# Expert rows added into per-token sums in DRAM by indirect stores, and the last tile's rows added from SBUF by one-hot products

## What was changed

- `y_d` gives way to `y_acc`, which has one row for each token behind 128 spare rows for empty slots, and is zeroed earlier. ScalarE multiplies each tile by its slot weights as it copies it out of PSUM, and GpSimd adds the rows into `y_acc` by an indirect DMA with addition. The weights come in slot order from one more product with the table. GpSimd issues the gather of a later tile ahead of the addition of this one.
- The last tile is not stored. VectorE weights it and scales it by each of the two gates, ScalarE and VectorE split it into high and low parts, and one-hot matrices `sel` bring its rows to their tokens in single-pass products.
- SyncE loads the five tiles of `y_acc` by plain DMAs once all additions have landed. TensorE sums the residual, the last tile's rows and the token sums of one tile in PSUM. Mean, variance and normalisation read PSUM directly.
- The filler products of line 1339 at the end, and those ahead of the first tile, are gone. A warming square root is put ahead of the last stage. Two of the five residual tiles are formed inside the first expert's step; the subtraction for the first rows is put ahead of one half of a weight split.

```diff
-        h2_d = nc.dram_tensor("h2_d", (T, D), F32, kind="Internal").ap()
-
-        y_d = nc.dram_tensor("y_d", ((SLOT_TILES + MAX_TILES) * P, D), F32, kind="Internal").ap()
+        h2_d = nc.dram_tensor("h2_d", (P + T, D), F32, kind="Internal").ap()
+
+        y_acc = nc.dram_tensor("y_acc", (P + T, D), F32, kind="Internal").ap()
...
+        yt = [zf[:, n:n + 1024] for n in (0, 2048, 4096, 6144, 29184)]
+        out = [zf[:, n:n + 1024] for n in (1024, 3072, 5120, 7168, 30208)]
...
-            sp.dma_start(y_d[E * P:SLOT_TILES * P, :].rearrange("(p r) (c n) -> p (r c) n", p=P, n=P),
-                         zeros[:, :].unsqueeze(1).to_broadcast([P, (SLOT_TILES - E) * KT, P])).then_inc(y_stored, 16)
+            sp.dma_start(y_acc[P:P + T, :].rearrange("(p r) (c n) -> p (r c) n", p=P, n=P),
+                         zeros[:, :].unsqueeze(1).to_broadcast([P, NT * KT, P])).then_inc(h2_stored, 16)
+            sp.dma_start(h2_d[0:P, :].rearrange("p (c n) -> p c n", n=P), zeros[:, :].unsqueeze(1).to_broadcast([P, KT, P])).then_inc(h2_stored, 16)
...
+            sp.wait_ge(all_added, 1)
+            for tt in range(NT):
+                sp.dma_start(yt[tt], y_acc[P + tt * P:P + (tt + 1) * P, :]).then_inc(yt_loaded[tt], 16)
...
+            def next_rows(j):
+                pool.wait_ge(hg_full, 16 * j)
+                pool.wait_ge(hg_turned, 2 * j)
+                gather(j)
+
+            def add_rows(m):
+                pool.wait_ge(y_stored, 16 * m + 16)
+                nc.gpsimd.tensor_copy(add_cell[:, :], slot_tok[:, bass.ds(m, 1)]).then_inc(add_cell_ready, 1)
+                pool.wait_ge(add_cell_ready, m + 1)
+                pool.wait_ge(y_out, 2 * m + 2)
+                pool.sem_inc(waited, 1)
+                nc.gpsimd.indirect_dma_start(y_acc, bass.IndirectOffsetOnAxis(ap=add_cell[:, :], axis=0), y_sb, None,
+                                             compute_op=ALU.add).then_inc(y_stored, 16)
...
+            for j in range(1, 3):
+                next_rows(j)
+            with pool.Fori(0, SLOT_TILES - 1) as m:
+                with pool.If(m < last_one):
+                    with pool.If(m + 2 < last_one):
+                        next_rows(m + 3)
+                    add_rows(m)
+            pool.wait_ge(y_stored, 16 * last_one + 16)
+            pool.sem_inc(all_added, 1)
...
-                A(y_sb[:, 0:512], bank[5][:, :], ACT.Copy).then_inc(y_out, 1)
-                A(y_sb[:, 512:D], bank[6][:, :], ACT.Copy).then_inc(y_out, 1)
-                act.wait_ge(y_out, 2 * n)
-                act.dma_start(y_d[bass.ds(P * n - P, P), :], y_sb).then_inc(y_stored, 16)
+                weight = slot_w[:, bass.ds(n - 1, 1)]
+                A(y_sb[:, 0:512], bank[5][:, :], ACT.Copy, scale=weight).then_inc(y_out, 1)
+                A(y_sb[:, 512:D], bank[6][:, :], ACT.Copy, scale=weight).then_inc(y_out, 1)
...
+            A(fin_sq[:, 0:1], eps_col[:, 0:1], ACT.Sqrt).then_inc(std_ready, 1)
+            act.wait_ge(std_ready, FIN_SEEN + 1)
+            act.wait_ge(d_lo, 2 * E)
             for n in range(2):
-                act.wait_ge(end_out, n + 1)
-                act.dma_start(y_d[bass.ds(P * last, P), n * 512:n * 512 + 512], y_end[:, n * 512:n * 512 + 512]).then_inc(y_stored, 16)
+                half = slice(n * 512, n * 512 + 512)
+                for kind in range(2):
+                    act.wait_ge(end_out, 2 * n + kind + 1)
+                    A(y_end_hl[kind][:, 0, half], y_end[kind][:, half], ACT.Copy).then_inc(end_hi, 1)
             for tt in range(NT):
-                y = yg[tt][0]
-                act.wait_ge(fin_in, tt + 1)
+                y = two_banks[(tt + 1) % 4][:, :]
+                act.wait_ge(fin_mm, tt + 1)
...
-            spin(18, 6)
+            pe.wait_ge(routing_in, 3)
+            for n in range(2 * NT):
+                last_w = MM(bank[6][:, 0:ROW_TILES], in_row_r[:, n, :].bitcast(F32), in_tile_w[:, n, :], start=(n == 0), stop=(n == 2 * NT - 1))
+            last_w.then_inc(slot_w_mm, 1)
...
-            pe.wait_ge(fin_diag, 2 * NT)
-            spin(44, 2)
-            for tt in range(NT):
-                pe.wait_ge(yg_loaded[tt], 32)
-                if tt >= 2:
-                    pe.wait_ge(fin_scaled, tt - 1)
+            pe.wait_ge(x1_ready, 2 * NT)
+
+            def residual(tt):
                 for n in range(2):
-                    for k in range(2):
-                        last = MM(bank[2 * (tt % 2) + n][:, :], fin_w[:, k * NT + tt, :], yg[tt][k][:, n * 512:(n + 1) * 512], start=(k == 0), stop=(k == 1))
-                    last.then_inc(fin_mm, 1)
+                    MM(two_banks[(tt + 1) % 4][:, n * 512:n * 512 + 512], ident[:, :], xr[:, tt, n * 512:n * 512 + 512], start=True, stop=False)
+
+            def end_rows(tt):
+                for n in range(2):
+                    for part in range(2):
+                        MM(two_banks[(tt + 1) % 4][:, n * 512:n * 512 + 512], sel[:, tt, :], y_end_hl[tt // NL][:, part, n * 512:n * 512 + 512], start=False, stop=False)
+
+            def token_rows(tt):
+                pe.wait_ge(fin_scaled, tt + 1)
+                for n in range(2):
+                    last = MM(two_banks[(tt + 1) % 4][:, n * 512:n * 512 + 512], ident[:, :], yt[tt][:, n * 512:n * 512 + 512], start=False, stop=True)
+                last.then_inc(fin_mm, 1)
+
+            residual(0)
+            pe.wait_ge(std_ready, FIN_SEEN + 1)
+            residual(1)
+            pe.wait_ge(end_lo, 3)
+            end_rows(0)
+            end_rows(1)
+            residual(2)
+            token_rows(0)
+            end_rows(2)
+            token_rows(1)
+            pe.wait_ge(end_lo, 4)
+            residual(3)
+            end_rows(3)
+            token_rows(2)
+            token_rows(3)
+            pe.wait_ge(fin_read, 1)
+            residual(4)
+            end_rows(4)
+            token_rows(4)
...
+                if first:
+                    residual_rows(range(3, NT))
...
-            for k in range(2):
-                for tt in range(NT):
-                    V.tensor_scalar(fin_w[:, k * NT + tt, :], ident[:, :], wtok[:, k, tt:tt + 1], None, ALU.mult).then_inc(fin_diag, 1)
+            dve.wait_ge(const_ready, 2)
+            then(V.tensor_copy(end_tok, slot_tok[:, bass.ds(last, 1)]))
+            then(V.tensor_copy(end_w, slot_w[:, bass.ds(last, 1)]))
+            for tt in range(NT):
+                V.tensor_scalar(sel[:, tt, :], sel_row, float(tt * P), end_tok, ALU.add, ALU.is_equal)
+            dve.wait_ge(rows2_loaded, 32)
             for n in range(2):
+                half = slice(n * 512, n * 512 + 512)
                 dve.wait_ge(down_mm, last + 1 + n)
-                V.tensor_copy(y_end[:, n * 512:n * 512 + 512], bank[n][:, :]).then_inc(end_out, 1)
-            dve.wait_ge(rows2_loaded, 64)
-
-            def combined(tt):
-
-                c = 0 if tt < NL else 1
-                y = yg[tt][0]
-                for n in range(2):
-                    half = slice(n * 512, (n + 1) * 512)
-                    dve.wait_ge(fin_mm, 2 * tt + n + 1)
-                    last = V.tensor_tensor(y[:, half], bank[2 * (tt % 2) + n][:, :], rows2[:, G2L + c, half], ALU.mult)
-                last.then_inc(fin_scaled, 1)
-                dve.wait_ge(fin_scaled, tt + 1)
-                V.tensor_tensor(y, y, xr[:, tt, :], ALU.add).then_inc(fin_in, 1)
-
-            combined(0)
+                for kind in range(2):
+                    V.scalar_tensor_tensor(out=y_end[kind][:, half], in0=bank[n][:, :], scalar=end_w, in1=rows2[:, G2L + kind, half], op0=ALU.mult, op1=ALU.mult).then_inc(end_out, 1)
+                for kind in range(2):
+                    dve.wait_ge(end_hi, 2 * n + kind + 1)
+                    V.tensor_tensor(y_end_hl[kind][:, 1, half], y_end[kind][:, half], y_end_hl[kind][:, 0, half].bitcast(F32), ALU.subtract).then_inc(end_lo, 1)
             for tt in range(NT):
-                if tt + 1 < NT:
-                    combined(tt + 1)
-                y, out = yg[tt]
-                dve.wait_ge(std_ready, FIN_SEEN + tt + 1)
+                dve.wait_ge(yt_loaded[tt], 32)
+                V.tensor_tensor(yt[tt], yt[tt], rows2[:, G2L if tt < NL else G2C, :], ALU.mult).then_inc(fin_scaled, 1)
+            dve.wait_ge(norm_rows_loaded, 48)
+            for tt in range(NT):
+                dve.wait_ge(std_ready, FIN_SEEN + tt + 2)
                 then(V.reciprocal(rstd[:, tt:tt + 1], rstd[:, tt:tt + 1]))
-                then(V.scalar_tensor_tensor(out=out, in0=y, scalar=fin_mean[:, tt:tt + 1], in1=rows2[:, LN2G, :], op0=ALU.add, op1=ALU.mult))
+                V.scalar_tensor_tensor(out=out[tt], in0=two_banks[(tt + 1) % 4][:, :], scalar=fin_mean[:, tt:tt + 1], in1=rows2[:, LN2G, :], op0=ALU.add, op1=ALU.mult).then_inc(fin_read, 1)
+                dve.wait_ge(fin_read, tt + 1)
                 for half in ((slice(0, D),) if tt < NT - 1 else (slice(0, 512), slice(512, D))):
```

(97 more changed lines are left out.)

## What the kernel has to compute

```python
def grouped_top2_moe(h, w_router, b_router, w_gate, w_up, w_down):
    ...
    y = jnp.zeros_like(h)
    for e in range(N_EXPERTS):
        a = jax.nn.silu(h @ w_gate[e]) * (h @ w_up[e])
        y = y + combine[..., e:e + 1] * (a @ w_down[e])
    return y
...
    h2 = x * (1 + scale2) + shift2
    y2 = grouped_top2_moe(h2, w_router, b_router, w_gate, w_up, w_down)
    x = layer_norm(ALPHA * x + gate2 * y2, ln2_g, ln2_b)
```

## Baseline

| what | value |
|---|---|
| median of 3 runs | 1127.66 us |
| time of the profiled execution | 1130.59 us |
| its span | 1128.3 us |
| granted TensorE clock, mean | 0.984 |
| TensorE busy | 1074.3 us (95%) |
| VectorE busy | 711.2 us (63%) |
| ScalarE busy | 478.4 us (42%) |
| the chain that ended last | PE 68%, DMA 11%, DVE 10%, ACT 4%, issue 4% |
| last of the down products ends | about 1080.3 us |
| the ten gathers from `y_d` are issued | 1085.0 to 1096.2 us |
| store of one tile into `y_d` | 17 times, 512 KB each, 11.6 us to landing in the stretch from 820 us |
| gather of one tile of `h2` | 13.5 us to landing in the same stretch |

### One profiled run, no edit

The page is one execution under the profiler, slowest core; times in us unless marked ns, Lnnn a source line. Parts: engine busy times, 40 slices in busy tenths (PEclk is TensorE's granted clock), DMA queues, the critical chain, the costliest instruction groups (busy, mean ns, idle before and its releaser), DMA issues.

```text
span 1128.3 us, 15870 instructions
## 1 busy us (share of the span) xinstructions
PE 1074.3 (95%) x6008; PEld 924.0 (82%) x6009; DVE 711.2 (63%) x1022; ACT 478.4 (42%) x594; POOL 85.6 (8%) x108
## 2 busy tenths in 40 slices
PE   6899999999999999999999999989999999999994
PEld 1688989999999997777889978877888888878771
DVE  5899885511222114477775566587468888888828
ACT  1632121113243223332542120415568888888805
POOL 3000000000000000000011200010011121212030
PEclk9999999999999999999999999699999999999997
DMA  8755622212222262305430081443499999999772
GB/s 352 308 193 218 220 98 76 78 38 94 76 75 76 74 205 94 103 19 129 151 149 1 1 317 56 187 160 154 191 384 388 394 413 415 395 406 396 303 261 115
DMA packets 43601, 218.87 MB, mean 194 GB/s; under 512 B 3705, under 2 KB 19301, under 8 KB 31385
## 3 DMA queue, kind: packets, MB, share of 16 engines
q1 hardware_dynamic: 35721, 191.66, 44.6%
q0 software_dynamic: 4512, 14.90, 3.8%
q10 hardware_dynamic: 3316, 11.58, 2.7%
HBM read 196.56 MB, written 21.57 MB: 193 GB/s over the span
## 4 chain that ended last, share of the span: by engine, by line
PE 68%; DMA 11%; DVE 10%; ACT 4%; issue 4%; SPq 1%; POOL 0%; ACTq 0%; DVEq 0%; POOLq 0%
PE bank L1005 18%; PE bank L1007 17%; PE bank L1006 17%; DMA z<-w_gate_rows 6%; DMA z<-h_d,a_col 3%; PE bank L1148 2%; PE bank L996 2%; DMA z<-x_cols 2%; PE bank L1162 2%; DVE g_hl L1898 2%; ACT g_hl L874 1%; PE bank L1164 1%; PE bank L1305 1%; PE bank L1065 1%; PE bank L1339 1%
## 5 line engine op out<-in xcount | busy, mean ns | idle before, releaser
L1005 PE MATMUL bank<-hT_hi,w_hl 128*128 128x320 f32 x704 | 218.5, 310 | 0.0
L1006 PE MATMUL bank<-hT_lo,w_hl 128*128 128x320 f32 x704 | 217.6, 309 | 0.0
L1007 PE MATMUL bank<-hT_hi,w_hl 128*128 128x320 f32 x704 | 217.5, 309 | 0.0
L1465 DVE TENSOR_TENSOR w_hl<-r,w_hl 128x1024 fp32r<-128x1024 f32 x52 | 63.2, 1222 | 138.6 <-ACT w_hl L691 138.6
L1005 PEld LDWEIGHTS bank<-hT_hi,w_hl 128*128 128x128 f32 x704 | 132.1, 188 | 6.1 <-issue 6.0
L1006 PEld LDWEIGHTS bank<-hT_lo,w_hl 128*128 128x128 f32 x704 | 132.1, 188 | 0.0
L1007 PEld LDWEIGHTS bank<-hT_hi,w_hl 128*128 128x128 f32 x704 | 132.1, 188 | 0.0
L691 ACT ACTIVATE w_hl<-r 128x1024 fp32r<-128x1024 f32 x52 | 54.1, 1052 | 93.5 <-PE bank L1007 93.5
L1898 DVE TENSOR_TENSOR g_hl<-z,g_hl 128x2048 fp32r<-128x2048 f32 x32 | 72.0, 2287 | 21.8 <-ACT g_hl L874 21.8
L1898 DVE TENSOR_TENSOR d_hl<-z,d_hl 128x2048 fp32r<-128x2048 f32 x30 | 67.4, 2288 | 20.0 <-ACT d_hl L874 20.0
L1556 DVE SCALAR_TENSOR_TENSOR z<-z,cond 128x512 f32<-128x512 f32 x112 | 75.4, 738 | 0.0
(11 more groups left out here) (364 smaller groups left out, 2237.6 us busy)
## 6 DMA issues: line engine op xcount, KB each, us to landing
z<-w_gate_rows SPq DMA_DIRECT2D x16, 2048.0 KB, 11.4
z<-w_up_rows SPq DMA_DIRECT2D x16, 2048.0 KB, 11.4
z<-w_down_rows SPq DMA_DIRECT2D x16, 2048.0 KB, 10.7
r<-w_in_blocks SPq DMA_DIRECT2D x26, 1024.0 KB, 4.7
z<-w_ada_blocks SPq DMA_DIRECT2D x8, 2048.0 KB, 8.7
y_d<-r ACTq DMA_DIRECT2D x17, 512.0 KB, 11.3
y_d<-zeros SPq DMA_DIRECT2D x1, 4608.0 KB, 19.4
r<-w_ada_blocks SPq DMA_DIRECT2D x4, 1024.0 KB, 8.1
```

The source lines that it names most:

```text
L1005: MM(dst, sta(0), mov(0), start=start, stop=False)
L1006: MM(dst, sta(0), mov(1), start=False, stop=False)
L1007: return MM(dst, sta(1), mov(0), start=False, stop=stop)
L1465: V.tensor_tensor(w[:, f % 2, 1], raw[f // 2][:, :, (f % 2) * P:(f % 2 + 1) * P], w[:, f % 2, 0].bitcast(F32), ALU.subtract).then_inc(w_lo, 1)
```

## Expected

It took DMA to bound the experts narrowly and a serial 48 us tail to bound the end: 1127.7 - 16 (tail) - 1.5 (residual tiles) + 18 (additions), about 1128, put at 1130 us for a lower clock; range 1109 to 1153.

## Timing with the edit

Change in run time: -1.2%.

The changed kernel takes 1115.29 us (median of four runs, 1113.31 to 1117.06) against 1127.63 us before. The ratio is 0.9878, with a 95% interval from 0.9854 to 0.9901. It is faster by 1.2%: 12.3 us by the medians, 13.8 us by the ratio. The prediction was 1130 us, no gain.

The account below looks back on a forecast made before the run.

Parts of the forecast that it names:

- The tail: Behind the last tile: the serial tail of 48 us shrinks, the end coming near 1112, 16 us less.
- TensorE set the pace there at 3 us per token tile: In the tail: VectorE has about 2.7 us per tile instead of 5.0, so TensorE, about 3 us, sets the pace.
- The experts' stretch: While the experts run: bound narrowly by DMA, 18.3 us per tile against 17.7 of products; additions cost 18 us.
- The failing step: Experts' stretch: all 16 DMA engines busy at 400 GB/s, so a tile's 7.3 MB needs 18.3 us.
- The price of an addition: Experts' stretch: an addition costs twice a plain store's 1.4 us, so 1.4 us more per tile.
- Residual tiles moved out from in front of the first expert: Ahead of the first expert: taking two residual tiles out may give 1 to 2 us more.
- A lower clock without the filler: TensorE may restart at a lower clock without its filler, so about 1128 was put at 1130 us.
- the case in which an addition costs no more than a store: Experts' stretch: the addition costs no more than a store, and the time is near 1111 us.
- the other: Experts' stretch: an addition costs 1.4 us more per tile in about 13 tiles, 18 us; time put at 1130.

## Review

### Why the prediction was right about the end and wrong about the experts' stretch

**The tail: right.** The forecast was that the end behind the last down product shrinks by 16 us. It shrank from 48.0 to 31.4 us, by 16.6. This is the main cause of the measured gain. It has two parts: the wait from the last down product to the first product with fetched sums became 6.5 us shorter, and what stands behind it 10.1 us (33.3 us before, 23.2 after).
- The landing. Before, the last tile's store came behind the last product and ten gathers behind the store, so the first summing product started 14.7 us after it. After the change the last tile stays in SBUF, the buffer on the chip, and is brought to its tokens by products with one-hot matrices. The addition of the tile before it goes out at 1078.6 us, during the last product, and the sums come by five plain loads; the start is 8.2 us behind the product. With the last tile sent through one more indirect addition, and nothing left of its one-hot products, the tail was 39.1 us: 7.7 us are lost again, as the loads of the sums go out 7.6 us later.
- VectorE. Before, each token tile cost VectorE 5.0 us. With only the gate scaling and the residual addition left out of the old end, and TensorE's sums read directly from PSUM, the memory in which it forms them, the old kernel's tail fell to 39.3 us, 8.7 us less. In the changed kernel the gate scaling waits for no product and the residual is summed by TensorE.

The forecast let TensorE set the pace there at 3 us per token tile, and the last four sums came 3.3 us apart (13.1 us from 1092.0 to 1105.1). Part of that is luck: residual, one-hot and token products of one tile take 4.4 us (1.72, 0.92 and 1.72), the one-hot ones not counted in the forecast, and three residual tiles and two tiles' one-hot products were done during the wait for the sums.

The additions land one after another because each waits for the one before it. The Trainium skill, DMA: Bandwidth & Descriptors, section Rules for kernel authors, says why it must: an accumulating DMA reads its destination and writes it later, and another write that lands in between is lost. No run here tried two at once on the same sums. Each link of that chain cost 6.2 to 6.5 us here behind the last weights (6.23, 6.48 and 6.16 us in the chains).

**The experts' stretch: wrong.** The forecast held that DMA sets the pace there at 18.3 us per tile, that an addition costs 1.4 us more than a plain store, and that each of 13 tiles pays this in full, 18 us. The stretch grew by 0.5 us, 327.1 to 327.6. Two steps were judged wrongly, the first far more than the second.
- The failing step took a DMA share of 1.00 and 400 GB/s for a ceiling. 7.34 MB at 400 GB/s gave 18.3 us, but the measured distance from gather to gather was 17.97 us on average before the change. TensorE alone needs 17.69 us: that came out for every tile once the additions were left out, and on average with plain indirect stores in their place, both times with TensorE busy for 200.00 of 200 us. The profile before had said it too: TensorE was busy for 198.04 of the 200 us, and only 2 us were left in which it could have waited for DMA. So there was a floor that DMA had to pass before it cost anything. With plain indirect stores the engines moved 415 GB/s (7.34 MB in 17.69 us). In the changed kernel it is 436 GB/s, if the 0.52 MB that an addition reads are counted to the 7.34 MB in 18.05 us. The share of busy time was 1.00 and 1.02 at these two, and 0.98 in the run without additions, where 385 GB/s were moved.
- The price of an addition was a term slightly too large: reading the destination took 1.1 us of all 16 engines and not 1.4. Of this the stretch felt 0.36 us per tile, 3.9 us in all against plain indirect stores. Against the kernel before even this does not show: it and two variants with the same experts' work and the same plain stores on ScalarE's queue gave 325.6 to 327.8 us, and the two kernels with one addition per tile 327.6 and 328.9. Why the old stores were no faster than that is open. That its gathers repeated one row for all empty slots was not the reason, since with a different spare row for each the time stayed at a ratio of 0.9989.

The Trainium skill, DMA: Bandwidth & Descriptors, section Where 436 GB/s comes from, gives the fabric between the engines and SBUF a ceiling of 435 GB/s. By that figure 7.34 MB need 16.9 us, an estimate, which is below TensorE's 17.69. The traces agree on the average over a tile: no kernel here went past 436 GB/s, reads of the additions counted; single slices of 4.25 us show up to 456. The same section says that for transfers between HBM and SBUF the HBM side, about 358 GB/s, is the limit. Here one core, running alone, moved 377 to 412 GB/s of recorded bytes over 200 us in every kernel, so for this case the measurement decides.

With every addition made twice the stretch grew by 41.0 us and the time to a ratio of 1.0292. The one store buffer is then held for about 17 us of each 21. Whether the bytes or this wait set the 21 us stays open, so that run gives no price for a lack of bandwidth alone.

**Residual tiles moved out from in front of the first expert: no gain.** Two of the five residual tiles were formed later, and the forecast allowed 1 to 2 us for it. VectorE's first operation on the first tile's gate and up products started 13.1 us after the second gather in both kernels, since TensorE's products were hardly ready sooner: before, VectorE came straight from the residual tiles, 0.7 us behind the end of these products; after, it stood idle for 3.1 us and waited for them.

**A lower clock without the filler: no.** The products that only kept TensorE busy while the gathers landed are gone, and the forecast added 2 us for a lower clock. The granted clock was 1.00 from 1080 to 1100 us and 0.89 from there to the end, and TensorE's last four products, from 1103.3 us, still took 1.73 us, as at 1.00. The old end had 0.88 in its wait for the gathers and 1.00 behind it, until TensorE had nothing left to do. The changed kernel's TensorE has its own work during the wait, the residual and one-hot products. With the last tile added like the others it had less and stood idle for 10.6 us, and the clock was 0.69 from 1090 to 1100 us and 0.75 from there to 1115.

The sum makes the miss plain. 1127.6 less 16.6 for the tail, with 0.5 for the stretch and 0.9 ahead of it, is 1112.4; the measured 1115.3 lies 2.9 us above, as much as the profiled execution of before lay above its median. The forecast named 1111 us as the case in which an addition costs no more than a store, but gave its weight to the other.

### What to carry to other kernels

A DMA share of 1.00 did not mean here that the stretch would get longer with more bytes: it stood beside 400 and 412 GB/s alike. Compare the period per tile with the other engine's own time per tile, and try the work with less traffic: if the period stops at a floor, there is room. Behind the last product count landings in a row, for each addition was some 6 us here; whatever the last tile makes is best kept on the chip, and what can be sent earlier should be sent before the last product ends.

### What the runs showed of the hardware that was not expected

- The read of an addition's destination is not in the recorded bytes. With 17 additions, with 17 plain indirect stores and with none, the page says the same for reading:

```profile
HBM read 193.94 MB, written 20.00 MB: 192 GB/s over the span
```

```profile
HBM read 193.94 MB, written 11.09 MB: 186 GB/s over the span
```

  The first row is of the changed kernel, the second of the one without additions; the 8.9 MB written by 17 additions are there, their 8.9 MB of reads are not. Only the time of the packets shows them (21.2% against 14.9%).
- One and the same work between 850 and 1050 us had a period from 17.77 to 17.97 us and gathers that landed in 11.7 to 13.5 us, from one execution to the next.
- A second addition per tile cost 3.0 us per tile, by its bytes or by the wait for its buffer, where reading the destination cost the first 0.36.
